# The first FFN's norm without its root, chunk by chunk, and shift products 48 columns wide

## What was changed

ScalarE forms the scale for each chunk as soon as its modulation tile is summed, multiplies `x` by it and rounds to the high half; VectorE computes the low half from `x` directly. The up products of step 0 go chunk by chunk for both blocks, with the sum of squares between them. The root is computed after that and multiplied onto the products of steps 0 to 2 out of PSUM by VectorE, before the bias and the gate. The scaled input with the root, which step 3 needs, is computed later, and step 3 goes chunk by chunk. The shift products have 48 equal columns in place of one. The loads are in another order: `x` and the parameters ahead of the modulation tiles, the third weight pair ahead of the shift's tiles.

```diff
           3: [[]] * 3 + spread(12, 17, 17) + [[]] * 2, 5: [[]] * 3 + spread(17, 18, 18) + [[]]}
 RAW = (2, 3, 5)
-SHIFT0 = {1: [(1, k) for k in range(4)], 2: [(1, k) for k in range(4, KD)]}
+SHIFT0 = {2: [(1, k) for k in range(KD)]}
+WIDE = 48
 _ab = iter([(6, k) for k in range(4, KD)] + [(7, k) for k in range(KD)])
...
             load_pair(0)
-            for k in range(2):
-                load_mod(0, k)
+            sp.dma_start(par_s[:, 0:PAR_FIRST], par[:, 0:PAR_FIRST]).then_inc(par_in, 16)
             sp.dma_start(x[:], xT).then_inc(x_in, 16)
-            sp.dma_start(par_s[:, 0:PAR_FIRST], par[:, 0:PAR_FIRST]).then_inc(par_in, 16)
-            for k in range(2, KD):
+            for k in range(KD):
                 load_mod(0, k)
             load_pair(1)
-            for k in range(4):
+            load_pair(2)
+            for k in range(KD):
                 load_mod(1, k)
-            load_pair(2)
             load_down(0)
-            for k in range(4, KD):
-                load_mod(1, k)
             for i, (kind, blocks) in enumerate(STAGES):
...
                             await_triple(t0 + j, 2)
                         for k in range(KD):
-                            if i == 0 and j == UNSHIFTED and b == 0:
-                                pe.wait_ge(h_ready, k + 1)
                             m = product(pw[j % (LAG + 1)][:, b * S:(b + 1) * S], weights(t0 + j, b, k, slice(0, P)), hidden(k),
...
                     m.then_inc(gu_ready, 1)
+                def up_plain_first():
+
+                    for k in range(KD):
+                        pe.wait_ge(plain_ready, k + 1)
+                        for b in range(2):
+                            if k == 0:
+                                await_triple(t0, b + 1)
+                            m = product(pw[0][:, b * S:(b + 1) * S], weights(t0, b, k, slice(0, P)), [raw_hi[:, k, :], raw_lo[:, k, :]],
+                                        start=(b == 0 and k == 0), stop=(k == KD - 1))
+                        if k == KD - 1:
+                            m.then_inc(gu_ready, 1)
+                        pe.wait_ge(sq_ready, k + 1)
+                        m = mm(pssq[:, 0:S], ones[:], sq[:, k, :], start=(k == 0), stop=(k == KD - 1))
+                    m.then_inc(ssq_ready, 1)
+
                 def up_plain(j):
                     for b in range(2):
                         await_triple(t0 + j, b + 1)
                         for k in range(KD):
-                            if j == b == 0:
-                                pe.wait_ge(plain_ready, k + 1)
                             m = product(pw[j][:, b * S:(b + 1) * S], weights(t0 + j, b, k, slice(0, P)), [raw_hi[:, k, :], raw_lo[:, k, :]],
...
                     pe.wait_ge(shift0_ready, 1)
+                    pe.wait_ge(root_ready, ROOT["norm", 0])
                     for b in range(2):
                         await_triple(t0 + j, b + 1)
                         for k in range(KD):
                             o = 2 * j + b
-                            m = product(pssq[:, S + o:S + o + 1] if j == 0 else acc[:, 1536 + o:1537 + o], weights(t0 + j, b, k, slice(0, P)), [shift0[:, 0, k:k + 1], shift0[:, 1, k:k + 1]],
+                            at = pssq[:, S + o * WIDE:S + (o + 1) * WIDE] if j == 0 else acc[:, 1536 + o * WIDE:1536 + (o + 1) * WIDE]
+                            m = product(at, weights(t0 + j, b, k, slice(0, P)), [shift0[:, h, k:k + 1].to_broadcast([P, WIDE]) for h in range(2)],
                                         start=(j < 2 and b == 0 and k == 0), stop=(k == KD - 1))
...
                         filter_tap(TAP_AT.index(j))
                     if i == 0 and j < UNSHIFTED:
-                        up_plain(j)
+                        if j:
+                            up_plain(j)
+                        else:
+                            up_plain_first()
                         if j == UNSHIFTED - 1:
...
                         pe.wait_ge(act_ready, f0)
                         up_raw(j)
-                    elif i and j == (2 if i in RAW else 0):
-                        if f0:
-                            pe.wait_ge(act_ready, f0)
+                    elif j == (2 if i in RAW else UNSHIFTED if i == 0 else 0):
+                        if f0 + j > LAG:
+                            pe.wait_ge(act_ready, f0 if i else j - LAG)
                         up_first(j)
...
             pe.wait_ge(ones_set, 1)
-            sumsq(0)
             for i, (kind, blocks) in enumerate(STAGES):
...
             def norm_plain():
+                act.wait_ge(base0_set, 1)
                 for k in range(KD):
-                    act.wait_ge(affine_ready, k + 1)
-                    fn(raw_hi[:, k, :], h[:, k, :], ACT.Copy).then_inc(plain_hi_ready, 1)
-                split_high(BEGIN[2:])
+                    act.wait_ge(mod_used, k + 1)
+                    fn(ada[:, 0, k:k + 1], macc[:, 0, k:k + 1], ACT.Identity, scale=pa("ng1", k), bias=ada[:, 1, k:k + 1]).then_inc(ada0_set, 1)
+                    act.wait_ge(ada0_set, k + 1)
+                    fn(raw_hi[:, k, :], x[:, k, :], ACT.Copy, scale=ada[:, 0, k:k + 1]).then_inc(plain_hi_ready, 1)
+                    if k == KD - 2:
+                        split_high(BEGIN[2:3])
+                split_high(BEGIN[3:4])
+                root_table()
+                root_of(0)
+                split_high(BEGIN[4:])
                 warm(ACT.Silu)
                 act.wait_ge(shift0_ready, 1)
             def hidden_plain(ks):
                 for k in ks:
+                    act.wait_ge(affine_ready, k + 1)
                     fn(h_hi[:, k, :], h[:, k, :], ACT.Identity, bias=modT[:, 1, k:k + 1]).then_inc(h_hi_ready, 1)
...
                 r = unit_rows(FIRST[i] + j)
                 if i == 0 and j < UNSHIFTED:
-                    act.wait_ge(gu_ready, j + 1)
+                    act.wait_ge(raw0_scaled, j + 1)
                     act.wait_ge(bias0_out, min(j, 1) + 1)
-                    fn(sig[:, j % 2, :], pw[j][:, 0:S], ACT.Silu, bias=bias0[:, 2 * j:2 * j + 1]).then_inc(silu_done, 1)
+                    fn(sig[:, j % 2, :], sig[:, j % 2, :], ACT.Silu, bias=bias0[:, 2 * j:2 * j + 1]).then_inc(silu_done, 1)
                 elif i in RAW and j < 2:
...
             split_high(BEGIN[0:2])
             squares(0)
-            root_table()
-            root_of(0)
             def pair_exp(i, kind, p):
...
             def norm_plain():
-                dve.wait_ge(mod_done, 1)
-                done(v.scalar_tensor_tensor(ada[:, 0, :], modT[:, 0, :], 1.0, pa("ng1", 0, KD), ALU.add, ALU.mult))
-                dve.wait_ge(root_ready, ROOT["norm", 0])
-                for k in range(KD + 2):
-                    if k < KD:
-                        v.scalar_tensor_tensor(h[:, k, :], x[:, k, :], ada[:, 0, k:k + 1], rs[:], ALU.mult, ALU.mult).then_inc(affine_ready, 1)
-                    if k >= 2:
-                        dve.wait_ge(plain_hi_ready, k - 1)
-                        v.tensor_tensor(raw_lo[:, k - 2, :], h[:, k - 2, :], raw_hi[:, k - 2, :], ALU.subtract).then_inc(plain_ready, 1)
-                split_low(BEGIN[2:4])
-                for g, k in SHIFT0[1]:
-                    mod_block(g, k)
-                split_low(BEGIN[4:6])
+                split_low(BEGIN[2:6])
                 for g, k in SHIFT0[2]:
                     mod_block(g, k)
                 dve.wait_ge(mod_done, 2)
                 done(v.tensor_copy(shift0[:, 0, :], modT[:, 1, :]))
                 v.tensor_tensor(shift0[:, 1, :], modT[:, 1, :], shift0[:, 0, :], ALU.subtract).then_inc(shift0_ready, 1)
+            def plain_low(k):
+
+                dve.wait_ge(plain_hi_ready, k + 1)
+                v.scalar_tensor_tensor(raw_lo[:, k, :], x[:, k, :], ada[:, 0, k:k + 1], raw_hi[:, k, :],
+                                       ALU.mult, ALU.subtract).then_inc(plain_ready, 1)
+
+            def affine_plain(k):
+
+                v.scalar_tensor_tensor(h[:, k, :], x[:, k, :], ada[:, 0, k:k + 1], rs[:], ALU.mult, ALU.mult).then_inc(affine_ready, 1)
+
             def hidden_plain(ks):
                 for k in ks:
+                    if k + 5 < KD:
+                        affine_plain(k + 5)
                     dve.wait_ge(h_hi_ready, k + 1)
...
                 def gated_plain(j):
+                    dve.wait_ge(gu_ready, j + 1)
+                    dve.wait_ge(root_ready, ROOT["norm", 0])
+                    v.tensor_tensor(gu[:, j % 2], pw[j][:].rearrange("p (b s) -> p b s", b=2),
+                                    rs[:].unsqueeze(1).to_broadcast([P, 2, S]), ALU.mult).then_inc(raw0_scaled, 1)
                     if j == 0:
                         split_low(BEGIN[6:])
-                    if j == 0:
                         dve.wait_ge(bias0_mm, 1)
-                        v.tensor_copy(bias0[:, 0:2], pssq[:, S:S + 2]).then_inc(bias0_out, 1)
+                        v.tensor_copy(bias0[:, 0:2], pssq[:, S:S + 2 * WIDE:WIDE]).then_inc(bias0_out, 1)
```

(18 more changed lines are left out.)

## What the kernel has to compute

```python
def rmsnorm(x, g):
    y = xf * lax.rsqrt(jnp.mean(xf * xf, axis=-1, keepdims=True) + EPS)
    return (y * g.astype(jnp.float32)).astype(x.dtype)

def adaln_in(x, g, m, i):
    return rmsnorm(x, g) * (1 + m[:, i, 1][:, None]) + m[:, i, 0][:, None]

def swiglu(h, w1, w3, w2):
    return (jax.nn.silu(h @ w1) * (h @ w3)) @ w2
...
    cond = jax.nn.silu(c)
        m = (cond @ w_mod[l] + b_mod[l]).reshape(bsz, 3, 3, D_MODEL)
        x = x + 0.5 * m[:, 0, 2][:, None] * swiglu(adaln_in(x, norm_g[l, 0], m, 0),
                                                   ffn_w1[l, 0], ffn_w3[l, 0], ffn_w2[l, 0])
```

## Baseline

| | us |
|---|---|
| median of three runs | 1846.6 |
| lowest and highest | 1845.76, 1850.58 |
| the profiled execution, its time | 1848.63 |
| the profiled execution, its span in the trace | 1846.8 |
| TensorE busy in the span | 1806.5 (98%) |
| VectorE busy in the span | 1400.1 (76%) |
| ScalarE busy in the span | 983.1 (53%) |

### Profiler output for the unedited kernel

One profiled execution on the slowest core, in us unless ns is written; L12 is line 12 of the kernel. 1 busy time (PEld: TensorE's weight loads), 2 busy tenths in 40 slices (PEclk: granted clock), 3 DMA queues, 4 the chain that ended last, 5 costly groups with the idle time before them and its releaser, 6 DMA issues.

```text
span 1846.8 us, 38856 instructions
## 1 busy us (share of the span) xinstructions
PE 1806.5 (98%) x16432; PEld 1577.3 (85%) x16432; DVE 1400.1 (76%) x2255; ACT 983.1 (53%) x1637; POOL 6.6 (0%) x15
## 2 busy tenths in 40 slices
PE   5999999999999999999999999999999999999998
PEld 4888788888888877888888888888888888878887
DVE  7898789988899877776676668876667766758664
ACT  4654666545645456454465446575446544566443
POOL 0000000000000000000000000000000000000000
PEclk9999999999999999999999999999999999999999
DMA  9899655998599833477756664367665666526661
GB/s 357 341 376 400 222 217 170 352 339 285 183 383 389 320 126 126 149 264 240 240 185 213 205 204 162 104 218 238 197 197 185 214 203 205 161 64 221 207 206 46
DMA packets 84808, 420.88 MB, mean 228 GB/s; under 512 B 9347, under 2 KB 9523, under 8 KB 57851
## 3 DMA queue, kind: packets, MB, share of 16 engines
q1 hardware_dynamic: 82700, 410.46, 62.8%
q0 software_dynamic: 1936, 7.95, 1.2%
HBM read 417.24 MB, written 1.13 MB: 227 GB/s over the span
## 4 chain that ended last, share of the span: by engine, by line
PE 84%; DVE 10%; ACT 3%; issue 1%; DMA 1%; SPq 0%; DVEq 0%; ACTq 0%
PE pw L557 18%; PE pw L559 18%; PE pw L558 18%; PE acc L557 9%; PE acc L559 9%; PE acc L558 9%; DVE ring_lo L1876 3%; PE acc L837 1%; DVE modw L1732 1%; DMA biasT<-wmod 1%; PE acc L856 1%; PE pssq L626 1%; ACT ring_hi L1356 1%; PE pw L817 0%; ACT prob L1406 0%
## 5 line engine op out<-in xcount | busy, mean ns | idle before, releaser
L557 PE MATMUL pw<-h_hi,ring_hi 128*128 128x256 bf16 x3048 | 831.8, 273 | 3.2 <-DVE biasT L2111 1.7
L558 PE MATMUL pw<-h_lo,ring_hi 128*128 128x256 bf16 x3048 | 831.2, 273 | 0.0
L559 PE MATMUL pw<-h_hi,ring_lo 128*128 128x256 bf16 x3048 | 831.2, 273 | 0.0
L1876 DVE TENSOR_TENSOR ring_lo<-land,ring_hi 128x1024 bf16<-128x1024 f32 x418 | 493.9, 1220 | 42.3 <-ACT ring_hi L1356 42.0
L1356 ACT ACTIVATE ring_hi<-land 128x1024 bf16<-128x1024 f32 x418 | 417.9, 1043 | 46.0 <-PE pw L559 17.9
L557 PE MATMUL acc<-a_hi,ring_hi 128*128 128x256 bf16 x1376 | 376.1, 273 | 0.0
L558 PE MATMUL acc<-a_lo,ring_hi 128*128 128x256 bf16 x1376 | 376.1, 273 | 0.0
L559 PE MATMUL acc<-a_hi,ring_lo 128*128 128x256 bf16 x1376 | 376.1, 273 | 0.0
L557 PEld LDWEIGHTS pw<-h_hi,ring_hi 128*128 128x128 bf16 x3048 | 298.3, 98 | 52.1 <-issue 10.0
L558 PEld LDWEIGHTS pw<-h_lo,ring_hi 128*128 128x128 bf16 x3048 | 298.5, 98 | 35.0 <-issue 0.3
L559 PEld LDWEIGHTS pw<-h_hi,ring_lo 128*128 128x128 bf16 x3048 | 298.4, 98 | 34.8
(11 more groups left out here) (330 smaller groups left out, 1752.0 us busy)
## 6 DMA issues: line engine op xcount, KB each, us to landing
land<-stream SPq DMA_DIRECT2D x207, 1024.0 KB, 5.8
land_d<-stream SPq DMA_DIRECT2D x209, 512.0 KB, 3.7
modw<-wmod SPq DMA_DIRECT2D x130, 512.0 KB, 6.4
biasT<-wmod SPq DMA_DIRECT2D x14, 512.0 KB, 12.1
biasT<-bias_rows POOLq DMA_DIRECT2D x3, 1536.0 KB, 10.1
biasT<-bias_rows POOLq DMA_DIRECT2D x1, 3072.0 KB, 17.0
land<-stream SPq DMA_DIRECT2D x4, 512.0 KB, 4.7
cst_s<-cst SPq DMA_DIRECT2D x1, 1792.0 KB, 10.4
```

The costliest lines, as they stand in the source:

```text
L557: mm(o, lhs[0], rhs[0], start=start, stop=False, skip_group_check=True)
L558: mm(o, lhs[0], rhs[1], start=False, stop=False, skip_group_check=True)
L559: return mm(o, lhs[1], rhs[0], start=False, stop=stop, skip_group_check=True)
L1876: v.tensor_tensor(ring_lo[:, t % RING, b, :], land[:, t % LAND, b, :] if b < 2 else land_d[:, DOWN_NO[t] % LAND, :], ring_hi[:, t % RING, ...
```

## A guess before measuring

VectorE was taken to set the pace up to the fourth step's low halves: -2.7 + 2.3 + 0.7, about +0.3 us, then +0.7 us for both blocks, about +1 us in all. Forecast: 1847.5 us, range 1843 to 1851.

## Measured

Change in run time: +0.14%.

The changed kernel takes 1850.48 us in the median (1847.14 to 1851.9); the kernel before, measured again beside it, 1847.1 us (1845.76 to 1850.58). The ratio is 1.0014 with a 95% interval of 1.0008 to 1.0020, so the change costs 1.5 to 3.7 us. The profiled execution took 1850.33 us, with a span of 1848.6 us.

The account below looks back on a forecast made before the run.

Parts of the forecast that it names:

- VectorE sets the pace: From about 20 us to the low halves of the fourth step's weights at 53.07 us, VectorE is busy almost without a gap.
- TensorE's early start is spent in waits: TensorE starts ten microseconds earlier, has its three steps done near 37.5 us and waits; two new waits of some 3 us.
- The shift 2.7 us earlier: On VectorE, with eight scalings of about 0.41 us removed ahead of it, the shift comes near 40.6 us, 2.7 us earlier.
- What is given back: On VectorE behind the shift: scalings return (3.3 us, perhaps 1 us in gaps), plus a 0.69 us PSUM product for three steps.
- the sum: VectorE at the fourth step's low halves: -2.7 + 2.3 + 0.7, so about +0.3 us.
- Both blocks at the first chunk, 0.7 us: The fourth step's up products want both weight blocks at their first chunk: +0.7 us.
- a slow clock saved behind the shift products: The slow clock there, 5.00 us for 27 matmuls, may be saved, but TensorE only waits longer then.
- its unlikely slower case: Two new waits bring TensorE back at the lower clock, about 2.4 us lost each, ending near 1852.4 us; chance of slower 0.08.

## Afterwards

### Why the prediction was right in its number and where its steps missed

The prediction was no change that counts, about +1 us, 1847.5 us in a range of 1843 to 1851 us. Measured were 1850.48 us, 0.14% (0.08% to 0.20%) above before: inside the range, but a loss of 3.4 us in the median where about 1 us was forecast.

**Main cause.** The 2.24 us that the changed kernel lost in the traces lie at the up products of step 3 (the fourth of the first FFN), the first that need the full hidden input: the work behind them, the down products of step 1, starts at 59.49 us in place of 57.25 us, and the difference stays to the end of the stage. Of the 2.24 us, 1.00 is the clock: with 27 throwaway products in that wait the same work started at 58.49 us. 0.72 is the order: with step 3 also block by block it started at 57.77 us. The other 0.52 is the width of the shift products, which after a wait of 4.0 us run mostly at the lower clock, take 4.9 us from the first start to the last and hold up VectorE: with one column wide products, step 3 block by block and no throwaway work the down products started at 57.25 us, as before the change (executions of one program differ by 0.2 us at this point).

**VectorE sets the pace, and TensorE's early start is spent in waits: right.** TensorE began step 0 at 14.9 us in place of 24.3, and then waited 4.0 us for the shift and 3.1 us for step 3's halves. The root-free start with its scalings is worth nothing measurable either way: with only the width and the order put back the kernel took 1846.08 us, 0.9998 (0.9988 to 1.0007) of before.

**The shift 2.7 us earlier: too much.** It came 1.76 us earlier. VectorE stood idle 0.98 us ahead of the last chunk, since ScalarE split a weight block of the next step first, and 1.37 us ahead of the third weight pair, whose high half ScalarE makes only after the root and its table load; the forecast named neither wait.

**What is given back, 2.3 us of scalings by the root and 0.7 us for the product out of PSUM: too much as well, and the sum right by luck.** Measured were 2.14 us from the shift to the low halves of step 3. So these came 0.38 us later where 0.3 was forecast, but only because a gain 0.94 us too large and a price 0.86 us too large cancelled. The prediction let about 1 us of the returning scalings fall into gaps; VectorE's idle time there was 1.78 us before and 0.36 us after, so about 1.4 us did. And the PSUM scaling of step 0 was no part of the price: without any of the three scalings step 3 started only 0.09 us earlier and the kernel still took 1849.58 us, for VectorE then waited 1.03 us for the shift products.

**Both blocks at the first chunk, 0.7 us: right.** It measured 0.72 us, with the clock kept up.

**The clock: the step that failed.** The prediction held that a slow clock saved behind the shift products would only let TensorE wait longer, which it did, and left the lower clock after the new waits to its unlikely slower case, 2.4 us each time. It came, at less than that price, behind both waits. Behind the 4.0 us wait the first products still had the full clock (granted 1.00); 0.5 us into them it fell to 0.50 and stretched the shift products, of which 0.5 us reached step 3. Behind the 3.12 us wait it took 1.00 us. Together that is 1.5 us that the sum did not hold. The starts of the 256 column products behind the second wait were 0.21 us apart up to 55.6 us and 0.11 us after. The Trainium skill, on the page "TensorE: Matmul & The Clock Gate", in "Part 1: The HAM clock gate", says that the default state is the throttled one and that activity releases it; the trace agrees, with 0.21 us between the first products after the wait, and the kernel with the wait filled agrees too, with 0.11 us from the first one on.

**Where the width's gain went.** The wide products do bring the clock up for the down products of step 0, whose starts took 2.5 us (46.55 to 49.07 us) in place of 4.7 (47.11 to 51.80 us). But these were not what step 3 waited for. In the kernel before, with the wide products alone, TensorE got 2.14 us of idle time for it and the work behind step 3 started at 57.22 us against 57.25. With one column wide products in the changed kernel, the lower clock fell into the down products, where it was free, and step 3 ran at the higher one: the work behind it started at 57.74 us, 1.75 us ahead of the changed kernel. In that traced execution 1.6 us of this were lost again near 210 us, at a granted clock of 0.63, and its median was 1847.93 us.

**What stays open.** The median of the kernel with the wait filled is 3.3 us below that of the changed kernel, while the start of the work behind step 3 differs by 1.0 us. In the two traced executions the rest lies near 1615 us: they are 1.1 us apart at 652 us and 3.4 us near the end (the last stage's sums of squares in the chain of waits at 1838.4 and 1835.0 us), and the changed kernel's has a stretch at the lower clock where the filled one's has none. The windows of the changed kernel, then of the filled one (the third number from the end is the granted clock):

```profile
1612.00:1618.00 6.00, 3.91 (x26) 2.82 (x25) 4.77 (x19) 4.50 (x16) 0.00 (x0) 0.80 0.39 130
1618.00:1624.00 6.00, 6.00 (x51) 4.83 (x51) 4.59 (x16) 3.64 (x12) 0.00 (x0) 0.91 0.50 175
```

```profile
1612.00:1618.00 6.00, 4.69 (x43) 4.12 (x44) 5.33 (x18) 4.66 (x18) 0.00 (x0) 1.00 0.29 98
1618.00:1624.00 6.00, 5.97 (x54) 4.25 (x53) 5.06 (x21) 4.92 (x17) 0.00 (x0) 1.00 0.72 203
```

The mean granted clock recorded for each execution fits: 0.997 or 0.998 in all ten of the filled kernel and in the three fastest of the changed one (1847.14 to 1847.98 us), 0.994 to 0.996 in sixteen of its other seventeen. Why the later stretch comes in some executions and not in others, and whether the change made it more frequent, is not shown. The kernel before has it in its trace too.

### What to carry to other kernels

An engine that is made faster ahead of a wait that another engine ends gets idle time for it, and on TensorE the work behind that wait may then run at the lower clock: ahead of the wait the slow stretch was free here, behind it, it cost 1 us. So look first at which engine hands over the next input. When a step goes chunk by chunk over two weight blocks, it wants both at its first chunk; block by block wants one, and here that was 0.72 us.

### What the runs showed of the hardware

- The stretch at the lower clock after almost the same wait had two lengths: after 3.12 us of waiting 0.21 us between products up to 55.6 us (3.2 us), after 2.85 us in the kernel without the scalings up to 58.4 us (6.0 us). Behind shorter waits at the same place the products were 0.11 us apart from the first on: 2.14 us in the kernel before with wide shift products, 1.18 and 1.40 us in the changed kernel with one column wide ones. The changed kernel's times spread from 1847.14 to 1851.9 us; with the wait filled, ten executions lay within 1846.69 and 1847.62 us.
- One column and 48 columns cost a product the same at the higher clock: in the kernel before, the starts are 0.025 us apart with either. The Trainium skill, "TensorE: Matmul & The Clock Gate", in "Wait — 56ns, not 53.3ns?", gives about 25 ns below which the distance of two starts does not fall however few the columns; these traces agree, with 0.025 us at one column. At the lower clock 48 columns were 0.04 us apart, one column 0.027.
- 27 products that nobody reads, put into an idle stretch, took 1.00 us off the work behind it.
